# Cache copies on another queue, smaller subtractions, and row normalisation on another engine in a hybrid decoder step

### What does this kernel compute?

```
h = rmsnorm(x, pre_w)
q_sb,k_sb,v_sb,g_sb,q_dl,k_dl,v_dl,g_dl = split(h @ w_in)      # 8 x 512 columns
o_sb: z = q k / 8 + bias;  a = exp(log_sigmoid(z) + reversed running sum of log_sigmoid(-z));  o = a v
o_dl: s = q k / 8 - slope * distance, three dilated windows joined;  p = exp(s) / sum(exp(s));  o = p v
y = x + rmsnorm( concat(gate(o_sb, g_sb), gate(o_dl, g_dl)) @ w_out, post_w )
k_dl_sample[:, :256] = cache_k_dil;  v_dl_sample[:, :256] = cache_v_dil    # old rows of the windows, copied
```

### What does the change do?

Three edits.

1. `copy_windows` is gone from SP. ACT issues the copies: in slots 12 and 32 of each of the eight attention phases it issues one transfer, one sequence of keys (slot 12) or values (slot 32), 512 KB each, 16 transfers in place of 8. The closing wait counts 16.
2. POOL subtracts each piece of the output weights in two instructions of 512 columns.
3. In dl phases DVE keeps the reciprocal, and the multiplication of the row moves to ACT as a Copy with a scale per partition, one slot later. ACT also waits, before the exp of row tile r (r of 4 or more), for the normalisation of tile r-4, since they share a column of `small`.

```diff
-            def copy_windows(i):
-                for kv in range(2):
-                    sp.dma_start(win_out[kv][bass.ds(2 * i, 2), 0:win, :], win_rows[kv][bass.ds(2 * i, 2)]).then_inc(rows_out, 16)
...
             def body(i, last):
-                copy_windows(i)
...
-            sp.wait_ge(rows_out, 16 * 8)
+            sp.wait_ge(rows_out, 16 * 16)
...
+            def copy_window(i, b, kv):
+                src = win_rows[kv][bass.ds(2 * i + b, 1)]
+                act.dma_start(win_out[kv][bass.ds(2 * i + b, 1), 0:win, :], src).then_inc(rows_out, 16)
...
                 if kind == "dl":
+                    if r >= 4:
+                        act.wait_ge(probable, NROWS * (phase_of(kind, i) - 1) + r - 3)
...
+            def normalise(i, r):
+                act.wait_ge(dl_rec, NROWS * i + r + 1)
+                av(row_tile(r), row_tile(r), ACT.Copy, scale=small[:, 8 + r % 4:9 + r % 4]).then_inc(probable, 1)
...
+                    for off, r in rows_at(s, 3):
+                        k_, i_ = row_of(kind, i, off)
+                        if k_ == "dl" and not (last if off else first):
+                            normalise(i_, r)
...
+                    if first == 0 and s in (12, 32):
+                        copy_window(i, 0 if kind == "sb" else 1, 0 if s == 12 else 1)
...
                 ve.reciprocal(small[:, 8 + r % 4:9 + r % 4], small[:, 8 + r % 4:9 + r % 4]).then_inc(dl_rec, 1)
-                dve.wait_ge(dl_rec, NROWS * i + r + 1)
-                ve.tensor_scalar(row, row, small[:, 8 + r % 4:9 + r % 4], None, ALU.mult).then_inc(probable, 1)
...
-                gp.tensor_tensor(wo_lo[:, e, :], wo_raw[:, e, :], wo_hi[:, e, :].bitcast(F32), ALU.subtract)\
-                    .then_inc(wo_set, 1)
+                for cols in (slice(0, 512), slice(512, D)):
+                    ins = gp.tensor_tensor(wo_lo[:, e, cols], wo_raw[:, e, cols], wo_hi[:, e, cols].bitcast(F32), ALU.subtract)
+                ins.then_inc(wo_set, 1)
```

More of the change, by code:

```diff
@@ L1439, in running_sum @@
                     return
-                row = row_tile(r)
                 dve.wait_ge(dl_exp, NROWS * i + r + 1)
                 ve.reciprocal(small[:, 8 + r % 4:9 + r % 4], small[:, 8 + r % 4:9 + r % 4]).then_inc(dl_rec, 1)
-                dve.wait_ge(dl_rec, NROWS * i + r + 1)
-                ve.tensor_scalar(row, row, small[:, 8 + r % 4:9 + r % 4], None, ALU.mult).then_inc(probable, 1)
             def prepare(j):
```

### Where does the old version spend its time?

The page is one execution under the profiler, slowest core; times in us unless marked ns, Lnnn a source line. Parts: engine busy times, 40 slices in busy tenths (PEclk is TensorE's granted clock), DMA queues, the critical chain, the costliest instruction groups (busy, mean ns, idle before and its releaser), DMA issues. The chain is left out here.

```text
span 988.6 us, 16307 instructions
## 1 busy us (share of the span) xinstructions
PE 879.1 (89%) x5526; PEld 782.1 (79%) x5526; DVE 579.6 (59%) x1171; ACT 463.5 (47%) x901; POOL 325.3 (33%) x271
## 2 busy tenths in 40 slices
PE   4999769999895999979799999979876799999995
PEld 3988669999785999968699998868765688888874
DVE  5657566775785667586667757866688312332222
ACT  6436444545664554465565436646466313222322
POOL 3336254221644412154443314544016211222111
PEclk9999979999997999999899999989895799999999
DMA  8132112022122112212212131120273435455301
GB/s 255 45 102 84 66 30 60 29 66 81 58 78 66 50 39 66 73 59 82 72 30 59 36 97 59 73 85 9 65 243 109 135 96 167 148 156 171 113 24 43
DMA packets 111959, 83.44 MB, mean 84 GB/s; under 512 B 7618, under 2 KB 106178, under 8 KB 111746
## 3 DMA queue, kind: packets, MB, share of 16 engines
q1 hardware_dynamic: 110722, 78.17, 25.5%
q10 hardware_dynamic: 1152, 4.19, 1.3%
HBM read 65.30 MB, written 25.43 MB: 92 GB/s over the span
## 5 line engine op out<-in xcount | busy, mean ns | idle before, releaser
L698 PE MATMUL proj_bank<-h_hi,w_hi 128*128 128x384 f32 (+1 forms) x768 | 279.3, 364 | 0.0
L700 PE MATMUL proj_bank<-h_hi,w_lo 128*128 128x384 f32 (+1 forms) x768 | 254.7, 332 | 0.0
L699 PE MATMUL proj_bank<-h_lo,w_hi 128*128 128x384 f32 (+1 forms) x768 | 254.1, 331 | 0.0
L1392 DVE TENSOR_TENSOR split<-sc_bank,split 128x512 fp32r<-128x512 f32 (+1 forms) x160 | 101.4, 634 | 117.6 <-ACT split L1078 116.8
L698 PEld LDWEIGHTS proj_bank<-h_hi,w_hi 128*128 128x128 f32 x768 | 147.8, 192 | 19.0 <-issue 15.7
L1656 POOL TENSOR_TENSOR work<-work 128x896 f32<-128x896 f32 (+7 forms) x64 | 95.9, 1503 | 165.8 <-DVE work L1438 165.8
L699 PEld LDWEIGHTS proj_bank<-h_lo,w_hi 128*128 128x128 f32 x768 | 148.1, 193 | 1.9 <-issue 1.9
L1078 ACT ACTIVATE split<-sc_bank 128x512 fp32r<-128x512 f32 (+1 forms) x160 | 87.8, 550 | 129.6 <-PE sc_bank L801 122.6
L700 PEld LDWEIGHTS proj_bank<-h_hi,w_lo 128*128 128x128 f32 x768 | 146.8, 191 | 0.0
L801 PE MATMUL sc_bank<-consts,work 128*128 128x128 f32 x576 | 95.2, 286 | 45.9 <-ACT work L1099 39.4
L801 PEld LDWEIGHTS sc_bank<-consts,work 128*128 128x128 f32 x576 | 73.9, 147 | 56.2 <-ACT work L1099 40.8
(11 more groups left out here) (153 smaller groups left out, 1486.6 us busy)
## 6 DMA issues: line engine op xcount, KB each, us to landing
w_raw<-in_w_in_dram SPq DMA_DIRECT2D x64, 256.0 KB, 2.9
out_dram<-stage SPq DMA_DIRECT2D x32, 192.0 KB
work<-in_x_prompt_dram SPq DMA_DIRECT2D x8, 512.0 KB, 8.4
tables<-in_c_prompt_table_dram ACTq DMA_DIRECT2D x8, 512.0 KB, 4.1
kc<-in_cache_k_sb_dram SPq DMA_DIRECT2D x64, 64.0 KB, 1.9
vc<-in_cache_v_sb_dram SPq DMA_DIRECT2D x64, 64.0 KB, 1.9
wo_raw<-in_w_out_dram SPq DMA_DIRECT2D x8, 512.0 KB, 7.1
kc<-in_cache_k_dil_dram SPq DMA_DIRECT2D x32, 128.0 KB, 2.4
```

Of the source, the lines that this page charges most:

```text
L698: mm(o, w_hi[s][:, k, :], h_hi[:, k, c0:c0 + n_all], start=(k == 0), stop=False)
L699: mm(o, w_hi[s][:, k, :], h_lo[:, k, c0:c0 + n_all], start=False, stop=False)
L700: last = mm(o, w_lo[s][:, k, :], h_hi[:, k, c0:c0 + n_all], start=False, stop=(k == NK - 1))
L1392: ve.tensor_tensor(a_lo[:, k % 2, 0:n], turn_bank(name, ("T", k))[:, 0:n], a_hi[:, k % 2, 0:n].bitcast(F32), ALU.subtract).then_inc(low_se ...
```

### How fast was the old version?

| what | value |
|---|---|
| device time, median of 2 runs | 989.28 us (988.58 and 989.98) |
| the profiled execution | 990.4 us, span of its instructions 988.6 us |
| granted TensorE clock, mean | 0.948 |
| PE busy | 879.1 us (89%) |
| DVE, ACT, POOL busy | 579.6 us (59%), 463.5 us (47%), 325.3 us (33%) |
| DMA | 83.44 MB, mean 84 GB/s |

### What did the forecast say?

PE was taken as the bound, losing 37.65 us in four sb-phase holes behind late weight loads. 990.4 - 27 (holes) - 5 (clock) - 4.5 (dl 3) = 953.9 us profiled, 952.5 us as median, range 940 to 968.

### Did it help?

Change in run time: -2.9%.

The changed kernel takes 960.64 us in the median (960.38 to 960.90 in two runs) against 989.28 us before: the ratio is 0.971, with a 95% interval of 0.9669 to 0.9752. That is 28.6 us less; I had predicted 952.5 us, within 940 to 968. The profiled execution took 960.9 us, with a span of 959.1 us (988.6 before) at a mean clock of 0.963 (0.948 before).

What follows compares the result with a forecast made beforehand.

Steps and rivals of the forecast that it cites:

- Edit 1, the holes: PE's four waits before the ninth block of sb phases, 37.65 us: moving the copies takes off 27 us.
- the chain of split, difference and exp: POOL's weight split and difference, then ACT's exp, before PE's ninth sb block: still consecutive, keeping 10.8 us of PE's wait.
- The spread of one sequence: Window copies: one 512 KB sequence spreads over all DMA engines, taking about 1.2 us rather than 19 us on one.
- the first of the two cases that I had left open there: DMA rule for one sequence: 16 engines if the 256 rows are the dividing dimension or software cuts the run.
- The rival of one engine per copy: Each copy holds one DMA engine 19 us, delaying dl 3's output weights by 15 us: 968 us; chance 0.14.
- The clock, 5 us: Lower-clock stretches behind the sb holes cost 8.2 us; with shorter holes, 5 us of it is gained.
- Edits 2 and 3 in dl 3, 4.5 us: Middle of dl 3: multiplications leave DVE, ACT becomes the bound at 23.7 of 27.5 us; gain 4.5 us.
- upper value of 5.9 us: Middle of dl 3: gain if PE's low part also precedes ACT's last two weight casts and a high part.
- the halved subtraction: POOL's output-weight subtraction in dl 3: counted at nothing alone, since DVE no longer multiplies behind it.
- Edit 3 elsewhere, counted at nothing: Other dl phases: rows cost ACT 10.8 us each, 43 us in all, hidden because ACT waits for PE.
- rival 3: ACT becomes the bound: 55.5 us of new work stands ahead of high parts PE needs, 1013 us; chance 0.06.
- The rival that the holes stay: Sb phases: POOL's idle only covered an equally late chain on DVE and ACT, about 980 us; chance 0.08.

Runs made afterwards that it cites:

- e1: The kernel before with only the window copies moved to ACT, one sequence each: 962.08 us, ratio 0.9709.
- e5: The changed kernel with copies as pairs of sequences again, issued by ACT at the start of each sb phase: 1037.32 us, ratio 1.0473.
- e6: The changed kernel with the copies back at SP's old place, as four transfers of one sequence each: 962.60 us, ratio 0.9718.
- e7: The changed kernel without the window copies and the wait for them: 963.02 us, ratio 0.9721.
- e9: The changed kernel with ACT's last exp of an sb row moved ahead of the next rows' first exp and log: 952.36 us, ratio 0.9615.
- e4: The kernel before with only the dl row multiplications moved to ACT, subtractions whole, copies still on SP: 992.41 us, ratio 1.0019.
- e2: The kernel before with the halved subtraction and the row multiplications on ACT, copies left on SP: 991.87 us, ratio 1.0016.
- e3: The kernel before with only POOL's output-weight subtraction halved: 984.83 us, ratio 0.9943.
- e12: The kernel before with copies moved and spread, subtractions halved, rows left on DVE, and ACT's last exp first in sb phases only: 948.85 us, ratio 0.9573.
- e8: The changed kernel with each dl row copied once more on ACT after scaling: 973.07 us, ratio 0.9829.
- e11: The changed kernel with POOL's split of the value weights three slots later, ACT's order unchanged: 955.14 us, ratio 0.9638.

### Why was the prediction right, and where its steps failed?

**Edit 1, the holes: right.** Predicted were 27 us off PE's wait and 10.8 us kept; the holes fell by 25.8 us and kept 11.9. Rows 5 had it: what POOL idles for the load is what PE gets back, and the chain of split, difference and exp remains. e1 shows that it is owed to the copies alone. That the load stood behind the copies on two engines was right, and that these engines count, not the queue, is shown by e5 and e6 only: the load is held for 42.5 to 43.8 us from the first copy's issue, from either queue. The prediction let the moved queue share that cause ("no longer stand behind them in one queue"), which e5 refutes. The change made both at once, so its own time can't tell them apart.

**The spread of one sequence: right.** Each of the 16 copies went over all 16 engines, and they landed after 4.3 us (keys) and 4.1 us (values) in the median. By the Trainium skill (DMA: Bandwidth & Descriptors, section "Why a DMA increments its semaphore by 16 and not by 1") two sequences make two parts. The traces agree: a DMA share of 0.13 for pairs in the earlier trace rows and of 0.12 in e5, and for one sequence 16 packets of 32 KB in the trace of the changed kernel, the first of the two cases that I had left open there. The rival of one engine per copy is refuted with it: the longest landing of a load from sb 0 on is 4.7 us, and e7 is no faster.

**The clock, 5 us: the step that failed.** The lower level came back behind holes that are together a third as long (11.9 us of 37.7). The stretches behind the second and third hole of the changed kernel (columns as the earlier trace rows):

```profile
290.00:293.40 3.40, 3.40 (x16) 3.28 (x16) 1.82 (x2) 2.46 (x4) 0.69 (x1) 0.50 0.22 63
464.10:467.50 3.40, 3.40 (x16) 2.85 (x14) 1.82 (x2) 2.24 (x4) 1.09 (x1) 0.50 0.10 31
```

Such a stretch follows three of the four holes. Three times 3.4 us at half speed cost 5.1 us against 8.2 for the 16.4 us of the earlier trace rows, and a new one at 252.4 to 255.8, at the turn from dl 0 to sb 1, takes 1.7 of it back: 1.4 us gained. PE's busy time in the sb phases, which fell by 1.1 us for the same work, says about the same. Over the whole span PE is busy at the lower level for 55.4 us, 58.6 before, which is 1.6 us by the same reckoning. In e9, with the holes at 0.9 to 1.7 us, the granted clock is 1.00 from 285 to 292, no stretch at the lower level follows any of the holes, and that sum is 40.7 us. The 11.4 us that its sb phases lose are 6.2 us of idle time and 5.2 of busy time; in sb 1 alone the granted clock rose from 0.96 to 1.00. So the term itself was real, but it was not to be had at holes of 3 us. My kept 10.8 us and the clock's 5 us were at odds, and I had no row of such a short hole to say so.

**Edits 2 and 3 in dl 3, 4.5 us: the size right, the cause half right.** dl 3 became 4.1 us shorter, and the stretch that answers to the earlier trace rows, as far behind the phase's start, is this:

```profile
705.50:733.00 27.50, 16.49 (x92) 14.15 (x93) 14.02 (x43) 25.10 (x52) 19.68 (x16) 0.70 0.78 270
```

ACT is the fullest engine with 25.10 us, for which I had worked out 23.7. DVE fell from 26.85 to 14.02. The prediction's upper value of 5.9 us doesn't add up: 3.8 and the three terms listed (1.05, 0.6 and 1.05) are 6.5. The 4.5 us that it took were a choice below both. But I had counted the halved subtraction at nothing. That is right beside edit 3 (0.5 us, e4 against e2) and wrong by itself: alone it gives 4.4 us of dl 3, and e3 is the only one of the three kernels without edit 1 that is faster than before (e2 to e4). The failing argument was that DVE had to stop multiplying first: it is enough that it multiplies beside shorter instructions on POOL.

**Edit 3 elsewhere, counted at nothing: failed.** A row on ACT also costs more than an exp of its shape. From the groups of ACT by shape in the changed kernel (line, form, count, busy us, mean ns, idle before), to hold against the earlier trace rows:

```profile
L1100 ACT ACTIVATE work<-work,small 128x1024 f32<-128x1024 f32 x8 | 9.1, 1138 | 0.7 <-DVE small L1453 0.7
...
L1100 ACT ACTIVATE work<-work,small 128x128 f32<-128x128 f32 x8 | 3.2, 395 | 2.2 <-DVE small L1453 2.2
```

That makes 12.3 us a phase where I had 10.8. It is hidden in dl 0 to 2, where ACT still waits for PE, 98.8 us in all before high parts where the earlier trace rows had 122.6, but the first rows of dl i are normalised at the end of sb i, and in sb 3 PE has no projection left to cover a late high part. ACT's timeline there, and PE's:

```profile
674.69 1.14 ACT L1087 ACTIVATE work<-work,small 128x1024 f32<-128x1024 f32 x1
675.82 1.14 ACT L1100 ACTIVATE work<-work,small 128x1024 f32<-128x1024 f32 x1
676.86 0.47 ACT L1077 ACTIVATE split<-sc_bank 128x384 fp32r<-128x384 f32 x1
```

```profile
675.43 0.39 PE L815 MATMUL o_bank<-split,v_st 128*128 128x256 f32 x1 [2.50 <-DVE split L1404]
...
677.97 0.58 PE L815 MATMUL o_bank<-split,v_st 128*128 128x256 f32 x1 [1.62 <-DVE split L1404]
```

The high part (L1077) stands behind the new copy (L1100), the low part on DVE behind it, and PE behind both. In e1 the same high part follows the exp with the row sum at once, and PE waits 0.39 us in place of 1.62; ACT's timeline there, and sb 3 in the columns of the earlier trace rows:

```profile
673.02 1.14 ACT L1085 ACTIVATE work<-work,small 128x1024 f32<-128x1024 f32 x1
674.15 0.47 ACT L1077 ACTIVATE split<-sc_bank 128x384 fp32r<-128x384 f32 x1
```

```profile
597.80:676.20 78.40, 71.40 (x463) 63.70 (x463) 59.97 (x118) 47.02 (x90) 35.15 (x31) 0.96 0.16 49
```

sb 3 takes 78.4 us without edit 3 and 81.8 with it; with the copies still on SP it is 84.4 (e3) and 87.7 (e2). The 3.3 to 3.4 us are found in both pairs, and they are most of the 4.1 that dl 3 gains. They are not all waiting. In the first pair PE is idle for 7.0 and 9.0 us and busy for 71.4 and 72.8 us: 2.0 us are waits, and 1.4 us the clock, since a stretch at the lower level follows the fourth hole of the changed kernel (634.7 to 638.1) and not that of e1. In the second pair 2.6 us are waits and 0.9 us busy time, and between e12 and e9, where no such stretch follows a hole, rows on ACT cost 1.4 us of waits and 0.1 of busy time. Whether edit 3 brings the clock's part along, or it fell so in these executions, stays open. This is rival 3 in small: its mechanism, ACT's new work ahead of a high part, is there, at 1.4 to 2.6 us of waits in sb 3 and not at 55.5. e8 draws the line: 12.4 of 42.0 further us are exposed, 0.30 of them, below the 0.58 from which that rival would have decided.

**The rival that the holes stay** is refuted by e1: they fell to 11.8 us with edit 1 alone.

**The sum.** 990.4 - 25.3 (sb phases) - 4.1 (dl 3) = 961.0, with 960.9 measured for the profiled execution; the 25.3 are 24.2 of idle time and 1.1 of busy time, which is the clock. The 24.2 are 25.8 of holes, less 1.6 of other waits, which fits the 2.0 in sb 3. Against my 953.9, the clock is missing by 3.9, the new waits by 1.6, the holes by 1.2 and dl 3 by 0.4; that is 7.1, the whole difference. The errors all lie on one side, and the forecast held because its range was wide enough for them.

**What stays open: which holes the clock answers.** No lower stretch follows the first of the four holes in the changed kernel, but one follows the same hole in e1. The two waits are 3.16 and 3.14 us long; the stretches behind them, the changed kernel's first:

```profile
120.50:123.90 3.40, 3.27 (x23) 2.95 (x24) 2.06 (x4) 2.54 (x5) 0.61 (x2) 1.00 0.00 0
120.50:123.90 3.40, 2.94 (x11) 2.94 (x12) 1.60 (x3) 2.16 (x5) 0.90 (x1) 0.51 0.00 0
```

In the five traces with holes of 2.2 to 3.2 us (the changed kernel, e1, e6, e7 and e8) a stretch at the lower level follows 16 of 20 holes, each starting within 1.4 us of the hole's end, and in the three with holes of 0.2 to 1.7 us (e9, e11, e12) none of 12. So at about 3 us the length of a hole alone does not decide it.

### What carries over to other kernels?

A transfer that is cut into few large parts holds those DMA engines for everyone, here for some 40 us and from either queue: look at the DMA share while a small load is late, and if it is k engines of 16, change the cut (e6, 29 us against e2 for two lines) before moving the work. A transfer that moves to another queue may also start later, and with a shape that holds engines that cost 45 us here (e5 against e2). When an engine is stalled by another engine's long instruction, try shortening that instruction first (e3); moving the stalled work costs the engine that takes it, and the bill comes in the phase where the bounding engine has no other work to hide it (e2 and e4). And when a wait has shrunk, read the order of instructions that is left in it: an exp moved to the front of its slot gave 8.3 us, and nearly half of what it took off the sb phases came from the clock (e9).

### What did the runs show of the hardware?

- Two copies of two sequences, on two engines, raised the longest landing of a weight load to 29.8 us from the same queue and to 42.2 us from another queue (e5). From the first copy's issue to the use of the held load it was 42.7 to 43.8 us in the one case and 42.5 to 42.9 us in the other. The same bytes spread over 16 engines left the longest landing at 9.5 us from the same queue (e6), as without any copies (10.0, e7).
- The lower level of the clock followed holes of 2.3 to 3.2 us in three of four places of the changed kernel, each time for 3.4 us with PE full, and in 16 of 20 over five traces; behind holes of 0.2 to 1.7 us it did not come (e9, e11, e12).
- ACT's scaled copy from SBUF to SBUF takes 395 ns for 128 columns and 1138 ns for 1024, 0.08 to 0.1 us more than an exp of the same shape, 300 and 1056 ns.
- A multiplication of 128 columns on DVE took 2.18 us beside whole subtractions on POOL and 1.12 us beside halved ones (e3), and eleven multiplications of dl 3 took 16.33 and 10.25 us.
